# Pick weights earlier, the last v rows in u buffers, and half chunks of 256 by 1024 in the expert block of a two-block network

### What is the reference?

```python
def peer(xn, w_q, keys1, keys2, u, v):       # T = 256 tokens, D = 1024, 8 heads, 16 picks of 128 * 128 experts
    q = (xt @ w_q).reshape(T, PEER_HEADS, 2, PEER_HALF)
    s1, s2 = ...                             # queries against two sets of 128 keys
    v1, i1 = lax.top_k(s1, PEER_TOPK)
    v2, i2 = lax.top_k(s2, PEER_TOPK)
    sc, ci = lax.top_k(cand, PEER_TOPK)      # 16 of the 16 * 16 sums
    gates = jax.nn.softmax(sc, axis=-1)
    ...
    ub = jnp.take(u, eb, axis=0)             # 128 picked rows of u for each token
    hb = jax.nn.gelu(jnp.einsum('tkd,td->tk', ub, xb), approximate=False)
    vb = jnp.take(v, eb, axis=0)             # and 128 rows of v
    return jnp.einsum('tk,tkd->td', gb * hb, vb)

def first_block(...):
    for i in range(2):
        h = rmsnorm(x, norm_mix[i])
        proj = h @ w_in[i]                   # 1024 x 3088
        mixed = ...                          # differential attention, short convolution, gated linear attention
        x = x + mixed @ w_out[i]             # 1024 x 1024
        x = x + peer(rmsnorm(x, norm_ffn[i]), peer_w_q[i], peer_keys1[i], peer_keys2[i], peer_u[i], peer_v[i])
    return rmsnorm(x, norm_final)

def reference(...):
    x = first_block(...)
    return second_block(x, ...)              # swiglu layers, dilated attention, retention: not touched here
```

### What was edited?

`weight` of a head is computed before the first dot of the next head and not after its second; `share` moves to two picks before the head's end. The lags of the v gather, the diagonal and the weighted sum go from 18, 19, 21 picks to 17, 16, 19, so that all diagonals of a head come ahead of the next head's gelu. Of the last 16 v rows, numbers 502 to 507 go into the six u buffers, and 508 to 511 then follow in the v ring. For the stages after the first, the matrices of the output and of the first two chunks of w_in (queries and keys) are loaded as pieces of 256 rows by 1024 columns in place of 512 by 512; TensorE fills two banks from each piece, so that the queries' and the keys' projections end together. The order of the steps around them is moved to suit.

```diff
 BANKED = 26
 PICKS = PH * TOPK
 SHARED = STAGES * PICKS - TOPK
-LAG_V, LAG_DIAG, LAG_SUM = 18, 19, 21
+LAG_V, LAG_DIAG, LAG_SUM = 17, 16, 19
 
 
 EVEN = (2, 3, 4, 5, 6, 7, 8, 9)
...
     i, h = divmod(u - 1, PH)
     return ROUTE_STEPS[(0, 1, 1, 2)[i]][h]
 
+def in_u_row(n):
+    return SHARED + RING_V <= n < SHARED + RING_V + RING
+def u_turn(n):
+    return STAGES * PICKS + n - SHARED - RING_V
+def v_turn(n):
+    return n if n < SHARED + RING_V else n - RING
 HALF = KD // 2 * CH
 NHALF = 3
 IN_ORDER = (4, 0, 1, 5, 2, 3)
...
     "xupd": 18, "sum": 20, "normed": 22, "tail": 27, "gate": 30, "scan": 33, "diff0": 34, "diff1": 37, "glaq": 40,
     "kdn": 42, "prod0": 42, "rope": 46, "prod1": 48, "lam": 50, "sc0": 63, "states": 64, "sc1": 66, "sm0": 67,
     "intra": 69, "sc2": 72, "inter": 74, "sm1": 75, "sc3": 80, "gstats": 82, "convz": 83, "sm2": 84, "conv": 86,
-    "sm3": 89, "stats": 95, "stats2": 96, "o0a": 101, "o1a": 104, "sum2": 104, "normed2": 107, "hT2": 109,
+    "sm3": 89, "stats": 96, "stats2": 97, "o0a": 104, "o1a": 104, "sum2": 104, "normed2": 107, "hT2": 109,
     "tokens": 19, "final": 20, "pre": 24, "early": 28, "mul0": 50, "mul1": 61, "mul2": 74, "mul3": 87}
 ACT_AT = {
-    "hT": 26, "gate": 33, "p4b": 34, "exps": 36, "trg": 37, "p0b": 40, "decay0": 40, "decay1": 43, "kdn": 46,
+    "hT": 26, "gate": 33, "p4b": 34, "exps": 36, "trg": 37, "p0b": 46, "decay0": 40, "decay1": 43, "kdn": 48,
     "p1b": 47, "trq": 56, "p5b": 58, "trk": 59, "lam": 60, "sc0": 66, "wts": 66, "sc1": 69, "av0": 71, "p2b": 73,
     "sc2": 75, "pv0": 76, "av1": 79, "p3b": 81, "sc3": 83, "pv1": 84, "trG": 85, "trc": 87, "av2": 88, "pv2": 89,
     "av3": 93, "pv3": 96, "stats": 96, "trO": 100, "hT2": 111, "q0b": 117, "qt0": 118, "qs0": 122, "q1b": 123,
     "qt1": 128, "q2b": 129, "qs1": 131, "qt2": 134, "q3b": 136, "qs2": 137, "qt3": 138, "qs3": 140,
     "tokens": 20, "columns": 35, "silu0": 48, "silu1": 59, "turn0": 63, "silu2": 72, "turn1": 76, "silu3": 85, "turn2": 88, "turn3": 96}
 PE_AT = {
-    "hT": 26, "tail": 28, "p4a": 30, "gate": 32, "p4b": 32, "trg": 36, "p0a": 37, "p0b": 39, "p1a": 42, "kdn": 46,
-    "p1b": 46, "c0": 49, "p5a": 53, "trq": 56, "p5b": 57, "trk": 59, "c1": 60, "sc0": 65, "states": 65, "p2a": 66,
+    "hT": 26, "tail": 28, "p4a": 30, "gate": 32, "p4b": 32, "trg": 36, "p0a": 37, "p0b": 39, "p1a": 42, "kdn": 47,
+    "p1b": 45, "c0": 49, "p5a": 53, "trq": 56, "p5b": 57, "trk": 59, "c1": 60, "sc0": 65, "states": 65, "p2a": 66,
     "sc1": 68, "intra": 69, "av0": 71, "p2b": 72, "sc2": 74, "inter": 75, "pv0": 75, "p3a": 76, "av1": 79, "p3b": 80,
     "sc3": 82, "pv1": 83, "trG": 86, "trc": 87, "av2": 88, "pv2": 89, "o0b": 90, "av3": 93, "o1b": 93, "pv3": 96,
     "trO": 100, "o0a": 102, "o1a": 105, "hT2": 111, "q0a": 113, "q0b": 116, "qt0": 118, "q1a": 119, "qs0": 122,
...
     "sum": 26, "diff0": 41, "diff1": 44, "inter": 80, "stats": 100, "sum2": 111,
     "final": 22, "pre": 26}
 BASE = [-PE_AT["qs0"] - 2, -6] + [PICKS * (i - 1) for i in range(2, STAGES + 1)]
-FOR_ACT = ["hT0", "hT1", "p4", "gT", "p0", "kdT", "p1", "qT", "p5", "kT", "a0", "p2", "o0", "a1", "p3", "o1", "ogT", "cT",
+FOR_ACT = ["hT0", "hT1", "p4", "gT", "p0", "p1", "kdT", "qT", "p5", "kT", "a0", "p2", "o0", "a1", "p3", "o1", "ogT", "cT",
            "a2", "o2", "a3", "o3", "oT", "xT0", "xT1", "q0", "t0", "s0", "q1", "t1", "q2", "s1", "t2", "q3", "s2", "t3", "s3"]
 
 
...
         onehot = vrow[:, 2:4, :].rearrange("p a n -> p (a n)")
         buckets = urow[:, 2, 0:NG * AH]
         opening_parts = mixer_parts(urow[:, 0:2, :].rearrange("p a n -> p (a n)"))
+        def v_place(n):
+            return urow[:, u_turn(n) % RING, :] if in_u_row(n) else vrow[:, v_turn(n) % RING_V, :]
         kept_place = [arena[:, NHALF * HALF:2 * SLOT]]
         score = part(PH, 2, NKEY)
         rs2 = part(2, NKEY)
...
                     if between is not None:
                         between(k)
                 held[0] = after
+                return ins
+            def wide_piece(outs, piece, first, last):
+                n = halves.n
+                halves.add(1)
+                s = n % NHALF
+                pe.wait_ge(h_ready[s], 16 * (n // NHALF + 1))
+                wk = wh[:, s, :].rearrange("p (k c n) -> p k c n", k=2, c=2)
+                for k in range(2):
+                    for c in range(2):
+                        ins = nc.tensor.matmul(outs[c], h1[:, 2 * piece + k, :], wk[:, k, c, :],
+                                               start=first and k == 0, stop=last and k == 1)
+                        if k == 0 and c == 0:
+                            free_half(ins)
+                held[0] = h_free[s]
                 return ins
 
             def awake(n):
...
                 yield "trg"
                 pe.wait_ge(took[0], acted(i, "p4"))
                 transposes("gT", [proj[:, 1792 + b * P:1792 + (b + 1) * P] for b in range(2)])
-                yield from chunk(0, "p0")
-
-                def decayed_keys():
-                    yield "kdn"
-                    pe.wait_ge(dve_pe, from_dve.add(1))
-                    transposes("kdT", [kd[:]])
-
-                yield from chunk(1, "p1", decayed_keys)
+                pair = []
+                for n, name in enumerate(("p0a", "p0b", "p1a", "p1b")):
+                    yield name
+                    if n == 0:
+                        pair = [act_bank("p0"), act_bank("p1")]
+                    ins = wide_piece(pair, n, n == 0, n == 3)
+                ins.then_inc(filled[0], 2)
+                yield "kdn"
+                pe.wait_ge(dve_pe, from_dve.add(1))
+                transposes("kdT", [kd[:]])
                 yield "c0"
                 contractions(0)
 
...
                     if c == 0:
                         pe.wait_ge(dve_pe, from_dve.add(1))
                         pe.wait_ge(took[0], acted(i, "ogT"))
-                    outs.append(dve_bank())
-                    half_chunk(outs[c], 1, first=1)
+                        outs = [dve_bank(), dve_bank()]
+                    wide_piece(outs, 2 + c, c == 0, False)
                     yield f"{('av', 'pv')[c]}3"
                     (weighted, attended)[c](3)
                 yield "trO"
...
                     yield f"o{c}a"
                     if c == 0:
                         pe.wait_ge(took[0], acted(i, "oT"))
-                    half_chunk(outs[c], 0, first=1).then_inc(filled[1], 1)
+                    ins = wide_piece(outs, c, False, c == 1)
+                ins.then_inc(filled[1], 2)
 
                 yield "hT2"
                 tile_to_hT(t, ("xT0", "xT1"))
...
                 if n % PICKS == 0:
                     pe.wait_ge(maps_read, (i + 1) * QH)
                 pe.wait_ge(diag_ready, n + 1)
-                pe.wait_ge(v_ready[n % RING_V], 16 * (n // RING_V + 1))
+                if in_u_row(n):
+                    pe.wait_ge(u_ready[u_turn(n) % RING], 16 * (u_turn(n) // RING + 1))
+                else:
+                    pe.wait_ge(v_ready[v_turn(n) % RING_V], 16 * (v_turn(n) // RING_V + 1))
                 for half in range(1 if n >= SHARED else 2):
                     ins = nc.tensor.matmul(pb[:, 2 * t + half, :], diag[:, n % DIAGS, :],
-                                           vrow[:, n % RING_V, half * CH:(half + 1) * CH],
+                                           v_place(n)[:, half * CH:(half + 1) * CH],
                                            start=n % PICKS == 0, stop=(n + 1) % PICKS == 0 or half == 1 and n + 1 == SHARED)
                 ins.then_inc(v_used, 1)
 
...
                 heads = STAGES * PH
                 for n in range(STAGES * PICKS):
                     u, k = divmod(n, TOPK)
+                    if k == 0 and u:
+                        weight(u - 1)
                     dot(n)
-                    if k == 0 and u:
-                        share(u - 1)
-                    if k == 1 and u:
-                        weight(u - 1)
+                    if k == TOPK - 2:
+                        share(u)
                     if 1 < u + 1 < heads:
                         if k == 0:
                             chosen = route(u + 1)
...
                     mixers.upto(n)
                     if n == PICKS * (STAGES - 1) + DVE_AT["xupd"]:
                         added(STAGES - 2)
-                share(heads - 1)
                 weight(heads - 1)
                 dve.wait_ge(wgt_ready, heads)
                 for n in range(SHARED, STAGES * PICKS):
-                    dve.wait_ge(v_ready[n % RING_V], 16 * (n // RING_V + 1))
+                    if in_u_row(n):
+                        dve.wait_ge(u_ready[u_turn(n) % RING], 16 * (u_turn(n) // RING + 1))
+                    else:
+                        dve.wait_ge(v_ready[v_turn(n) % RING_V], 16 * (v_turn(n) // RING_V + 1))
                     if n > SHARED:
                         dve.wait_ge(v_added, n - SHARED)
```

(40 more changed lines are left out.)

### Where does the old version spend its time?

The page is one execution under the profiler, slowest core; times in us unless marked ns, Lnnn a source line. Parts: engine busy times, 40 slices in busy tenths (PEclk is TensorE's granted clock), DMA queues, the critical chain, the costliest instruction groups (busy, mean ns, idle before and its releaser), DMA issues.

```text
span 3117.5 us, 32793 instructions
## 1 busy us (share of the span) xinstructions
PE 2839.3 (91%) x11360; PEld 1701.1 (55%) x11360; DVE 1906.9 (61%) x4102; ACT 860.9 (28%) x2130; POOL 1262.6 (41%) x1159
## 2 busy tenths in 40 slices
PE   8789888898888998968878998999999999999998
PEld 4334333343333443423323677998676775986675
DVE  4576756767557676656653335564675774763674
ACT  3232212222122221212211232222342442231342
POOL 1287766877857778676773002332000000000000
PEclk9999999999999899999999999999999999999999
DMA  6899999999999999999997537575553653444561
GB/s 215 309 370 405 405 405 406 402 403 405 399 403 398 399 406 393 401 392 408 409 409 261 172 122 165 143 174 153 177 202 108 230 203 104 150 143 174 169 203 68
DMA packets 434112, 878.01 MB, mean 282 GB/s; under 512 B 54347, under 2 KB 218987, under 8 KB 433820
## 3 DMA queue, kind: packets, MB, share of 16 engines
q0 software_dynamic: 150112, 547.27, 44.7%
q1 hardware_dynamic: 280752, 328.32, 32.2%
q10 hardware_dynamic: 3084, 0.31, 0.1%
HBM read 874.66 MB, written 1.16 MB: 281 GB/s over the span
## 4 chain that ended last, share of the span: by engine, by line
PE 56%; DMA 20%; POOL 12%; issue 5%; DVE 4%; ACT 3%; SPq 1%; POOLq 0%; DVEq 0%; ACTq 0%
DMA arena<-in_peer_v,arena 16%; PE pb L1417 13%; PE pb L1319 9%; PE pb L1780 6%; POOL arena L3991 6%; PE pb L1499 5%; POOL arena L3978 5%; PE pb L811 5%; PE pb L1653 5%; DMA arena<-in_peer_u,arena 4%; PE pb L1469 2%; PE pb L1650 2%; PE pb L720 2%; ACT arena L3656 2%; PE pb L1333 1%
## 5 line engine op out<-in xcount | busy, mean ns | idle before, releaser
L1319 PE MATMUL pb<-arena,hT 128*128 128x512 f32 x2016 | 969.6, 614 | 201.9 <-DMA arena<-in_peer_v,arena 176.5
L1319 PEld LDWEIGHTS pb<-arena,hT 128*128 128x128 f32 x2016 | 365.4, 193 | 732.8 <-issue 650.0
L2497 DVE CUSTOM_DVE_ANT_0 arena<-arena,xn 128x1024 f32<-128x1024 f32 x410 | 507.7, 1240 | 343.3 <-DMA arena<-in_peer_u,arena 342.3
L3991 POOL DMA_INDIRECT arena<-in_peer_v,arena x512 | 564.5, 1103 | 229.2 <-issue 117.0
L3978 POOL DMA_INDIRECT arena<-in_peer_u,arena x512 | 544.6, 1064 | 196.9 <-issue 145.5
L3901 POOL TENSOR_TENSOR st<-st,mhalf 128x1 f32<-128x1 f32 (+1 forms) x46 | 33.5, 728 | 1204.2 <-DVE st L1990 897.3
L811 PE MATMUL pb<-arena,hT 128*128 128x512 f32 x752 | 344.2, 600 | 7.7 <-ACT arena L3291 2.8
L1417 PE MATMUL pb<-arena 128*128 128x256 f32 x1280 | 285.3, 380 | 4.5 <-ACT arena L3622 3.3
L1417 PEld LDWEIGHTS pb<-arena 128*128 128x128 f32 x1280 | 242.7, 190 | 42.2 <-issue 9.2
L811 PEld LDWEIGHTS pb<-arena,hT 128*128 128x128 f32 x752 | 140.5, 191 | 175.9 <-issue 163.2
L1417 PE MATMUL pb<-arena,hT 128*128 128x256 f32 x960 | 221.2, 381 | 2.1 <-ACT hT L3217 2.1
(11 more groups left out here) (420 smaller groups left out, 3601.0 us busy)
## 6 DMA issues: line engine op xcount, KB each, us to landing
arena<-in_w_in SPq DMA_DIRECT2D x48, 1024.0 KB, 11.9
arena<-in_ffn_w_gate SPq DMA_DIRECT2D x44, 1024.0 KB, 5.5
arena<-in_ffn_w_up SPq DMA_DIRECT2D x44, 1024.0 KB, 8.1
arena<-in_ffn_w_down SPq DMA_DIRECT2D x44, 1024.0 KB, 10.1
arena<-in_attn_w_in SPq DMA_DIRECT2D x72, 512.0 KB, 7.0
arena<-in_ret_w_in SPq DMA_DIRECT2D x16, 2048.0 KB, 8.1
arena<-in_peer_w_q SPq DMA_DIRECT2D x28, 1024.0 KB, 11.7
arena<-in_w_out SPq DMA_DIRECT2D x16, 1024.0 KB, 11.7
```

The costliest lines, as they stand in the source:

```text
L1319: ins = nc.tensor.matmul(pb[:, 2 * t + half, :], diag[:, n % DIAGS, :], vrow[:, n % RING_V, half * CH:(half + 1) * CH], start=n % PICKS == ...
L2497: V.tensor_tensor_reduce(out=row, in0=row, in1=xn[:, n // PICKS % NT, :] if n < first else pflat[:, 0:D], scale=1.0, scalar=0.0, op0=ALU.m ...
L3991: G.indirect_dma_start(out=vrow[:, n % RING_V, :], out_offset=None, in_=table_v, in_offset=bass.IndirectOffsetOnAxis(ap=eid[:, u % 4, k:k ...
```

### How fast was the old version?

| what | before |
| --- | --- |
| runs, median (lowest, highest) | 3126.06 us (3119.24, 3126.21) |
| the profiled execution's own time | 3119.3 us |
| its span | 3117.5 us |
| busy in the span: PE, DVE, POOL, ACT | 91%, 61%, 41%, 28% |
| DMA, all queues | 878.01 MB, mean 282 GB/s |
| queue q0 (indirect) | 547.27 MB, 44.7% of 16 engines |
| queue q1 (the rest) | 328.32 MB, 32.2% of 16 engines |
| gelu of a head on ACT (L3557) | 32 times, 217 ns mean |
| chain that ended last | PE 56%, DMA 20%, POOL 12%, issue 5%, DVE 4%, ACT 3% |

### What was predicted before the run?

DMA was taken to bound the kernel up to about 1680 us. Gains of 5 to 6, about 3, and 2 to 3 us were summed to 11 us, taking 3126 to 3115 us, within 3100 to 3127 us.

### Did it help?

Change in run time: +0.21%.

With the change the kernel takes 3128.9 us (median of 22 runs, 3118.64 to 3135.67) against 3122.05 us before (22 runs, 3116.86 to 3126.21): a ratio of 1.0021, 95% interval 1.0014 to 1.0028. It is slower by 0.21%, between 6 and 7 us, where 11 us less had been forecast.

What follows compares the result with a forecast made beforehand.

Steps and rivals of the forecast that it cites:

- What it moves on DVE and ACT lies beside that bound.: Up to about 1680 us DMA bounds the kernel; earlier weights and shorter lags on VectorE and ScalarE lie beside that.
- The third term: Stretches with weights in the stream: earlier weights free v buffers earlier and reduce short dips in DMA rate, 2 to 3 us.
- The first term: End of the gathers: six of ten waiting v rows go into u buffers and fill the DMA hole, 5 to 6 us.
- The second term: Weight loads in three stages: wide pieces make packets 4 KB, moving 24 pieces of 1 MB faster, about 3 us.
- The way to the other side: Dots opening heads wait for gelu and weights: 31 heads lose 14 us, about 3140 us; slower at all given 0.07.

### Why was the prediction wrong?

**What was forecast.** 3115 us, 11 us faster, as the sum of 5 to 6 us at the end of the gathers, 3 us from packets of 4 KB, and 2 to 3 us from weights made earlier and shorter lags, with the argument that what the change moves on VectorE and ScalarE lies beside the bound, which is DMA. Measured were 3128.9 us against 3122.05 us, a ratio of 1.0021 (1.0014 to 1.0028).

**The main cause, which the forecast had not seen: the lag of the weighted sum.** TensorE's program does the mixers' matmuls of a step behind the weighted row of that step. The change moved the gather of the v row one pick nearer to the dots (18 to 17) and its use two picks (21 to 19). TensorE takes a row as soon as it has landed, and the rows landed 1.3 picks earlier (when the dots are at n + 16.7 and not n + 18.0), while the mixer step behind them was moved two picks earlier (n + 19 and not n + 21). So everything that TensorE makes for VectorE and ScalarE comes later against the dots, a pick being 3.06 us in the mean: its rows, behind which these steps begin, ended 6.0 us ahead of the dot of the same step before and 3.5 us after. VectorE's waits for TensorE and ScalarE grew from 37.7 to 95.9 us, the longest for the attention's scores from 3.1 to 6.2 us. The dots behind these waits free their u buffers late, GpSimd issues nothing, and the DMA engines idle 40.5 us between the first dot and the last where they had idled 33.3 (that time less the bytes moved in it at 410 GB/s). That 7.2 us is the loss. With the lag at 20 in place of 19 and all else of the change kept, the lead is 5.9 us, the idle time 33.8 us and the ratio 1.0004 (0.9995 to 1.0013); with 18 they are 1.4 us, 62.4 us and 1.0088 (1.0072 to 1.0104). One number moves the time through all three values.

**The step that failed.** "What it moves on DVE and ACT lies beside that bound." The engines have spare time on average, but each runs one fixed order, in which dots stand behind mixer work that waits for TensorE. The six u buffers covered these waits in the kernel before (the longest for the attention's scores 3.1 us) and no longer all of them after the change (6.2 us); the DMA idled 7.2 us more. The lags were looked at for what they free (v buffers a pick earlier), and not for what stands behind the row in the same program. The third term, 2 to 3 us of gain from earlier weights and shorter lags, was in truth a loss of 7 us.

**The first term was mis-sized: 1.6 us and not 5 to 6.** The term: when the last dot is done, ten v rows have no buffer and the DMA rate falls; six of them go into the u buffers and fill the hole. From the last dot to the last v row it took 27.3 us before and 25.7 us after. The ten rows were a misreading: by the trace of the kernel before, thirteen (499 to 511) were not issued when the last dot ended at 1656.8 us. The six u buffers come free with dots 506 to 511, from 1654.1 to 1666.9 us, but GpSimd issues rows 495 to 501 first, which wait for TensorE to free v buffers, and row 502 goes out at 1673.2 us, 19 us after its buffer was free and behind most of the hole. Free buffers are not early loads when the issue order puts them behind rows that wait. The Trainium skill bears on it in "DMA: Bandwidth & Descriptors" (section "🔬 Anatomy of one DMA — SWDGE (gpsimd) path"): a wait for a semaphore is done by the issuing sequencer before dispatch, not by the DMA engines. By that, nothing behind such a wait in GpSimd's program can start; the trace agrees, with 1.6 us of GpSimd idling ahead of each of rows 495 to 499. Even the 1.6 us go with the shorter lag of the v gather rather than with the u buffers (one trace of each kernel): with the gather's lag at 18 it was 27.0 us with the u buffers for the last rows and 27.3 and 28.3 us without them, and with the lag at 17 and the rows issued in the order of their numbers it was 25.2 to 25.7 us in four kernels. And filling the hole would not have brought it either: with the six rows issued between those before them, DMA ran at 407 to 410 GB/s up to 1670 us, but rows are added in order, the last ones ahead of the six held up those that had landed, 11 rows were left for TensorE at 1675.8 us (11.4 us), and the ratio was 1.0007 (0.9996 to 1.0018).

**The second term has the right size in the packets, and the time does not show it.** One packet of 4 KB takes 163.8 ns, two of 2 KB take 172.6 ns, which makes 3.4 us for the 24 MB, as forecast. With the wide pieces alone the ratio was 1.0005 (0.9996 to 1.0014), which leaves out a gain of 3 us. In its trace the DMA idle time is 33.2 us as before, though distributed otherwise; that the moved steps cost what the packets give is likely and not shown.

**The way to the other side that was named** was VectorE waiting for the gelu ahead of each head's first dot. That wait is there, 11.4 us in 28 waits, but with the lag at 20 it is still 9.9 us and the kernel is as fast as before: the u buffers seem to cover it. The kernel got slower by another way.

**What stays open.** With all three lags as before and the rest of the change, the ratio was 1.0017 (1.0008 to 1.0026), nearly as slow as the change, though TensorE's rows ended 5.7 us ahead of the dots and VectorE's waits were down to 49.7 us. So the account above holds for the lag of the sum beside the change's own lag of the diagonals (16), and that kernel is slow in another way: in its trace the DMA engines idled 5.6 us more than before in the 32 picks from the 16th on. Early weights with late diagonals may cost some 4 us (its ratio less that of the wide pieces alone, 0.0012, which holds the u buffers of the last rows too); the intervals overlap, and no run isolates it. The new lags without the rest of the change were not tried.

### What carries over to other kernels?

When engines run fixed interleaved orders, a lag is not only the age of a buffer: it sets when everything behind that item in the same program runs. Before shortening one, compare it with the lag of the load that it waits for, and look in the waits for who is fed by the rest of that program. Here, with the change's other lags kept, a distance of three picks between load and use cost nothing that shows, two cost 0.2% and one 0.9%: when a load moves by one item, move its use by no more. And idle time of the bounding DMA is worth something only if what it would load earlier is also used earlier: look at the order of issue on one side and the order of use on the other.

### What did the runs show of the hardware that was not expected?

A halt of the engine that issues the gathers does not by itself leave the DMA engines idle. In the kernel with the sum's lag at 18, GpSimd issued no gather for 8.1 us and the rate over the 25 us from there was 402 GB/s, with 3.28 MB of weights from the other queue among them; after a halt of 8.4 us elsewhere, with 1.62 MB of weights, it was 353 GB/s. A gather of 128 rows of 4 KB took 11.6 us from issue to landing before (mean of all v rows), and 4.6 to 5.1 us for rows 499 to 501, which were issued in the hole at the end.

A packet of 2 KB costs 86.3 ns and one of 4 KB 163.8 ns, so 2 KB packets take 5% more time for their bytes, on the same engines that carry the indirect gathers at 165 ns for 4 KB.

TensorE's granted clock fell at the end of the gathers when the six v rows were issued early: TensorE was busy for 2.19 and 2.83 us of two stretches of 5 us, the granted clock was 0.74 in the second and 0.58 in the one behind it (toward the lower of its two levels, 1.2 of 2.4 GHz), and a row took 2.04 us for 1.10.
